# A conv, attention and SwiGLU backbone on eight cores: the order of the opening loads and norms, one unit for a head's context queries, and where attention's last norm and output projection wait

**Profiler page.** How to read it: one execution, slowest core, us unless ns; L and a number is a source line. 1 busy time by engine, 2 the same in 40 slices (tenths; PEclk the granted TensorE clock), 3 DMA queues, 4 the chain that set the end, 5 groups by cost and what they waited for, 6 DMA issues and landing times.

```text
span 2488.3 us, 39685 instructions; the slowest of 8 cores (2481.1 to 2488.3 us)
## 1 busy us (share of the span) xinstructions
PE 2352.5 (95%) x13368; PEld 1178.0 (47%) x13368; DVE 1110.7 (45%) x1653; ACT 1328.1 (53%) x1800; POOL 180.3 (7%) x258
## 2 busy tenths in 40 slices
PE   2899999999999999888899999999899999999997
PEld 1355555555555554544333343333345555555544
DVE  2533536642025412667455677666545531034213
ACT  1433457432135524557899999999866331133222
POOL 1000000100000000234300000000000000000000
PEclk9899999999999999899999999999999999999999
DMA  9644654874336651731222000001045563447522
GB/s 183 152 77 66 128 111 139 169 165 80 58 63 150 143 106 51 161 95 45 54 43 46 16 1 1 1 1 35 14 132 177 111 144 63 74 90 167 121 47 102
DMA packets 105425, 222.89 MB, mean 90 GB/s; under 512 B 15888, under 2 KB 38768, under 8 KB 104848
## 3 DMA queue, kind: packets, MB, share of 16 engines
q0 software_dynamic: 28640, 109.77, 26.6%
q1 hardware_dynamic: 76592, 110.58, 14.0%
HBM read 278.07 MB, written 43.06 MB: 129 GB/s over the span
## 4 chain that ended last, share of the span: by engine, by line
PE 84%; DVE 6%; ACT 4%; DMA 3%; issue 3%; DVEq 0%; POOL 0%; ACTq 0%; SPq 0%; POOLq 0%
PE psum L808 29%; PE psum L1156 11%; PE psum L1174 9%; PE psum L766 8%; PE psum L829 8%; PE psum L748 5%; PE psum L707 3%; PE psum L907 2%; DMA xblk<-x 2%; DVE ntmp L2007 2%; PE psum L1098 2%; PE psum L918 1%; PE psum L949 1%; DMA cw<-cw 1%; PE psum L885 1%
## 5 line engine op out<-in xcount | busy, mean ns | idle before, releaser
L808 PE MATMUL psum<-HB,wgu 128*128 128x512 bf16 (+2 forms) x4224 | 773.1, 343 | 0.0
L1548 ACT ACTIVATE pT<-psum 128x1024 bf16<-128x1024 f32 (+1 forms) x608 | 561.6, 999 | 33.8 <-PE psum L1156 29.8
L808 PEld LDWEIGHTS psum<-HB,wgu 128*128 128x128 bf16 x4224 | 407.9, 97 | 351.1 <-issue 0.4
L1665 DVE SCALAR_TENSOR_TENSOR actb<-psum,fbias,tmpf 128x512 bf16<-128x512 f32 (+1 forms) x264 | 174.6, 661 | 594.4 <-PE psum L808 506.7
L1315 ACT ACTIVATE tmpf<-psum,fbias 128x512 f32<-128x512 f32 (+1 forms) x264 | 160.5, 614 | 335.2 <-PE psum L808 292.9
L2007 DVE RECIPROCAL ntmp<-psum 64x512 f32<-64x512 f32 x80 | 268.4, 3355 | 154.4 <-PE psum L1174 139.4
L766 PE MATMUL psum<-actb,wdb 128*128 128x512 bf16 (+1 forms) x1056 | 196.7, 345 | 0.0
L829 PE MATMUL psum<-actb,wdb 128*128 128x512 bf16 (+1 forms) x1056 | 190.7, 344 | 0.0
L1174 PE MATMUL psum<-pT,VG 128*128 128x512 bf16 (+1 forms) x608 | 177.9, 374 | 4.2 <-DVE QG L2018 4.2
L1174 PE MATMUL psum<-pT,VM 128*128 128x512 bf16 (+1 forms) x608 | 177.5, 373 | 4.1 <-DVE HB L2018 3.8
L1156 PE MATMUL psum<-QG,KG 128*128 128x512 bf16 (+1 forms) x608 | 177.5, 373 | 4.0 <-ACT pT L1548 2.2
(11 more groups left out here) (255 smaller groups left out, 2321.9 us busy)
## 6 DMA issues: line engine op xcount, KB each, us to landing
wgu<-wgu POOLq DMA_DIRECT2D x88, 512.0 KB, 7.0
x_scr<-xblk SPq DMA_DIRECT2D x12, 2048.0 KB, 7.5
xblk<-x_scr SPq DMA_DIRECT2D x12, 2048.0 KB, 14.3
wdb<-wdn POOLq DMA_DIRECT2D x32, 704.0 KB, 9.2
xblk<-x SPq DMA_DIRECT2D x8, 2048.0 KB, 16.1
awby<-ada_w POOLq DMA_DIRECT2D x16, 512.0 KB, 5.3
y<-xblk SPq DMA_DIRECT2D x4, 2048.0 KB, 8.6
awb<-ada_w POOLq DMA_DIRECT2D x13, 512.0 KB, 19.1
```

Of the source, the lines that this page charges most:

```text
L808: i = pe.matmul(ps[b][:, :m], wgu[s][:, kc, half * 128:(half + 1) * 128], HB[gi][:, kc, lt:lt + m], start=(kc == 0), stop=(kc == 7))
L1548: act.activation(pT[u % 4][:, :, :n], psum[:, b:b + 2, :n], AF.Exp, scale=0.125 if HEADS[j][0] == "g" else 96.0 ** -0.5).then_inc(*pe_x.in ...
L1665: dve.scalar_tensor_tensor(actb[:, hc, lt:lt + n], p[:, :n], fbias[:, hc, 1, v:v + 1], tmpf[t_i % 4][:, :n], ALU.add, ALU.mult).then_inc(* ...
```

**Old kernel.**

| what | value |
|---|---|
| runs of the kernel before | 2488.84, 2663.19, 2879.69 us (median 2663.19) |
| the profiled execution's own time | 2489.91 us |
| its span, slowest core (all cores) | 2488.3 us (2481.1 to 2488.3) |
| TensorE busy | 2352.5 us, 95% |
| ScalarE busy | 1328.1 us, 53% |
| VectorE busy | 1110.7 us, 45% |
| mean granted TensorE clock, each core | 0.983 to 0.986 |
| TensorE busy in 0 to 80 us | 31.1 us |
| TensorE busy in 1000 to 1200 us (attention's input projections) | 167.5 us |
| TensorE / ScalarE busy in 1200 to 1400 us (attention) | 193.3 / 190.2 us |
| second block of x: requested, landed | 34.83 us, 24.60 us later |

**Computes.**

```python
def _modulate(h, shift, scale):
    return h * (1.0 + scale[:, None, :]) + shift[:, None, :]
...
        hp = _modulate(_rmsnorm(xp, norm_pre[l, 0]), mp[:, 0], mp[:, 1])
        hs = _modulate(_rmsnorm(xs, norm_pre[l, 0]), ms[:, 0], ms[:, 1])
...
            op = _attn_merge(qc, kc, vc, qm, km, vm, attn_w_out[j])
...
        xp = xp + mp[:, 2][:, None, :] * _rmsnorm(op, norm_post[l, 0])
        fp = _modulate(_rmsnorm(xp, norm_pre[l, 1]), mp[:, 3], mp[:, 4])
        xp = xp + mp[:, 5][:, None, :] * _rmsnorm(_swiglu(fp, ffn_w_gate[l], ffn_w_up[l], ffn_w_down[l]), norm_post[l, 1])
```

**Change tried.** In the front, TensorE takes the sums of squares of the first x block ahead of the four scale products. The second x block is requested when the second shift piece has landed, no longer when the second weight slice has. The last two weight slices are requested once the second x block has landed; the modulation pieces 8 to 12 once the last x block has landed. At k = 0, the shift products and first biases stand ahead of the second block's sums, which now follow the third slice's products (ci = 2); ScalarE and VectorE take the gates of k = 0 in a matching order.

In attention, the two context sequences of a head make one unit of 512 columns: four score products of 256 columns, one exponential over 1024, four value products. In the latent heads' list, these units stand between latent units of single heads. The output projection waits, block by block, for the last head that writes the block, and ScalarE's own wait for the last head is gone. The norm that ends the second feed-forward group (context block 2304) takes its last steps at later ticks, and is drained ahead of the sixth input block of attention instead of the fourth.

```diff
@@ -69,8 +69,8 @@
 
 CLOSE_LAT = dict(start=0, mm0=(0, 0, 0, 2), r0=3, post=_even(5, n=8), sq1=(8, 10, 13, 15), mm1=(11, 13, 16, 18), r1=19,
                  pre=_even(21, n=8, per=2), mod=_even(22, n=8, per=2))
-CLOSE_CTX = dict(start=0, mm0=(0, 0, 0, 2), r0=4, post=_even(8, n=8), sq1=(12, 14, 16, 18), mm1=(20, 22, 24, 26), r1=27,
-                 pre=_even(30, n=8, per=2), mod=_even(31, n=8, per=2))
+CLOSE_CTX = dict(start=0, mm0=(0, 0, 0, 2), r0=4, post=_even(8, n=8), sq1=(12, 14, 16, 18), mm1=(20, 22, 24, 26), r1=29,
+                 pre=_even(44, n=8, per=2), mod=_even(46, n=8, per=2))
 DOWN_SLOT = (2, 0, 1, 6, 4, 5, 3, 7)
 DOWN_ORDER = {0: (0, 1, 2, 3, 6, 4, 5, 7), 1: (4, 5, 0, 1, 2, 3, 6, 7)}
 DOWN_TICKS = {512: (5, 10, 16, 21), 256: (10, 21)}
@@ -107,11 +107,14 @@
 def _heads():
 
 
-    for who in ("g", "m"):
-        for p in range(4):
-            for blk in LAT_BLOCKS[:2] + [None] + LAT_BLOCKS[2:]:
-                for hh in range(2):
-                    yield who, p, 2 * p + hh, blk
+    a, b, c, d = LAT_BLOCKS
+    for p in range(4):
+        for blk in (a, b, None, c, d):
+            for hh in range(2):
+                yield "g", p, 2 * p + hh, blk
+    for p in range(4):
+        for blk, hh in ((a, 0), (a, 1), (b, 0), (None, 0), (b, 1), (c, 0), (None, 1), (c, 1), (d, 0), (d, 1)):
+            yield "m", p, 2 * p + hh, blk
 
 
 HEADS = list(_heads())
@@ -122,11 +125,14 @@
 UNITS = []
 for _j, (_who, _p, _h, _blk) in enumerate(HEADS):
     if _blk is None:
-        for _i, _b in enumerate(CTX_BLOCKS):
-            UNITS.append((_j, 18 + 2 * _i, _b, True, _i == 1))
+        UNITS.append((_j, 18, (NS, 0, 1024, 512, 1), True, True))
     else:
         for _i in range(9):
             UNITS.append((_j, 2 * _i, _blk, _i == 0, _i == 8))
+LAST_HEAD = {}
+for _j, (_who, _p, _h, _blk) in enumerate(HEADS):
+    for _b in CTX_BLOCKS if _blk is None else [_blk]:
+        LAST_HEAD[_b[0]] = _j
 LAST_UNIT = {_u[0]: _n for _n, _u in enumerate(UNITS)}
 FIRST_UNIT = {_u[0]: _n for _n, _u in reversed(list(enumerate(UNITS)))}
 
@@ -737,8 +743,8 @@
                 if l == 0:
                     pe.wait_ge(*z_out[v].at("all"))
                     pe.wait_ge(*yaw.at((3, 4 if v else 0)))
-                elif bi == 0:
-                    pe.wait_ge(*ctw.at(len(HEADS) - 1))
+                else:
+                    pe.wait_ge(*ctw.at(LAST_HEAD[gt]))
                 side.push(norm(job_no[((l, 0), gt)], NORM_AT[gt]), 0)
                 for nch in range(8):
                     b = bk.take(("wo", l, gt, nch), wov, (l, gt, nch))
@@ -838,11 +844,11 @@
 
         pe.wait_ge(*cs_ok.at("ctx"))
         pe.wait_ge(*const_ok.at("all"))
+        for c in range(0, 8, 2):
+            sums(0, 1, c)
         for ng in ADA_SCALE:
             for _ in ada(0, ng):
                 pass
-        for c in range(0, 8, 2):
-            sums(0, 1, c)
 
         def glu_bias(ci):
 
@@ -886,13 +892,14 @@
                                           HB[grp][:, kc, lt:lt + n], start=(kc == 0), stop=(kc == 7))
                     i.then_inc(*cin.inc((who, ci, k)))
                     if (k, ci, half) == (0, 1, 1):
-                        for c in range(0, 8, 2):
-                            sums(1, 1, c)
                         for ng in ADA_FIRST[4:]:
                             for _ in ada(0, ng):
                                 pass
                         glu_bias(0)
                         glu_bias(1)
+                    if (k, ci, half) == (0, 2, 1):
+                        for c in range(0, 8, 2):
+                            sums(1, 1, c)
                     if 0 < k < CONV_STEPS - 1 and (ci, half) in ((0, 1), (1, 0)):
                         for c in (4, 6) if ci else (0, 2):
                             sums(k + 1, 1, c)
@@ -1017,7 +1024,7 @@
 
         pe.wait_ge(*kw_ld.at("all"))
         for bi, (gt, grp, lt, n, v) in enumerate(ATT_BLOCKS):
-            if bi == 3:
+            if bi == 5:
                 side.drain()
             pe.wait_ge(*nh.at((h_key(1, 0, gt), 7)))
             h = QM[grp]
@@ -1133,15 +1140,33 @@
             latent_query(len(ATT_BLOCKS) - 1, who, i_, b)
 
 
+        def context_scores(u, b, who, p, h):
+            for q, (gt, grp, lt, n, v) in enumerate(CTX_BLOCKS):
+                if p == 0 and h == 0:
+                    if who == "g":
+                        pe.wait_ge(*qd.at(("qn", gt, 3)))
+                    else:
+                        pe.wait_ge(*qrow.at(gt))
+                        pe.wait_ge(*qac.at(("qn", gt, 3)))
+                kt, x = ((KG[:, h // 4 * 2 + h % 2, :], QG[grp][:, p, lt:lt + n]) if who == "g" else
+                         (KM[p % 2 * 2 + h % 2][:, :], QM[grp][0:96, h, lt:lt + n]))
+                for i in range(2):
+                    k0 = (18 + 2 * q + i) * 128
+                    m = pe.matmul(ps[b + q][:, 256 * i:256 * i + 256], kt[:, k0:k0 + 128], x, start=True, stop=True)
+            m.then_inc(*sm.inc(u))
+
         def scores(u):
             j, kc, (gt, grp, lt, n, v), first, last = UNITS[u]
             who, p, h, _ = HEADS[j]
             b = bs.take(("S", u), pe_x, u, 2)
             for x in bs.free:
                 pe.wait_ge(*x[0].at(x[1]))
+            if v:
+                context_scores(u, b, who, p, h)
+                return
             if who == "g":
                 if p == 0 and first and h == 0:
-                    pe.wait_ge(*qd.at(("qn", gt, 3) if v else ("QG", gt, 3)))
+                    pe.wait_ge(*qd.at(("QG", gt, 3)))
                 if p == 0 and h == 0 and u == 0:
                     pe.wait_ge(*kdup.at("all"))
                 kt, q = KG[:, h // 4 * 2 + h % 2, :], QG[grp][:, p, lt:lt + n]
@@ -1159,20 +1184,26 @@
         def values(u):
             j, kc, (gt, grp, lt, n, v), first, last = UNITS[u]
             who, p, h, blk = HEADS[j]
-            if first and (blk is not None or gt == CTX_BLOCKS[0][0]):
+            if first:
                 bv.take(("O", j), ctw, j)
                 for x in bv.free:
                     pe.wait_ge(*x[0].at(x[1]))
-            c0 = 0 if blk is not None or gt == CTX_BLOCKS[0][0] else 256
             b = bv.of[("O", j)]
+
+            def vt(k):
+                if who == "g":
+                    return VG[:, k, h // 4 * 64:h // 4 * 64 + 128]
+                return VM[p % 2][:, k, h % 2 * 64:h % 2 * 64 + 128]
+
             pe.wait_ge(*pe_x.at(u))
-            for i in range(2):
-                if who == "g":
-                    vt = VG[:, kc + i, h // 4 * 64:h // 4 * 64 + 128]
-                else:
-                    vt = VM[p % 2][:, kc + i, h % 2 * 64:h % 2 * 64 + 128]
-                m = pe.matmul(ps[b][:, c0:c0 + n], vt, pT[u % 4][:, i, :n], start=(first and i == 0),
-                              stop=((last or blk is None) and i == 1))
+            if blk is None:
+                for q in range(2):
+                    for i in range(2):
+                        m = pe.matmul(ps[b][:, 256 * q:256 * q + 256], vt(kc + 2 * q + i), pT[u % 4][:, q, 256 * i:256 * i + 256],
+                                      start=(i == 0), stop=(i == 1))
+            else:
+                for i in range(2):
+                    m = pe.matmul(ps[b][:, :n], vt(kc + i), pT[u % 4][:, i, :n], start=(first and i == 0), stop=(last and i == 1))
             m.then_inc(*pvm.inc(u))
 
         def latent_kv(p, step):
@@ -1346,6 +1377,14 @@
         rstd(0, 1)
         for k in range(CONV_STEPS):
             more = k + 1 < CONV_STEPS
+            if k == 0:
+                gate(0, 0)
+                gate(1, 0)
+                squares_in(1)
+                gate(2, 0)
+                rstd(1, 1)
+                gate(3, 0)
+                continue
             if more:
                 squares_in(k + 1)
             gate(0, k)
@@ -1547,7 +1586,6 @@
             b = bs.of[("S", u)]
             act.activation(pT[u % 4][:, :, :n], psum[:, b:b + 2, :n], AF.Exp, scale=0.125 if HEADS[j][0] == "g" else 96.0 ** -0.5
                            ).then_inc(*pe_x.inc(u))
-        act.wait_ge(*ctw.at(len(HEADS) - 1))
         wout(1, None)
         ffn(1)
         side.drain()
@@ -1750,6 +1788,18 @@
                 taps(g)
             if k in (2, 3):
                 dve.wait_ge(*z_in[k % 2].at(k - 2))
+            if k == 0:
+                gated(0, 0)
+                gated(1, 0)
+                glu_bias(2)
+                gated(2, 0)
+                glu_bias(3)
+                for c in range(4):
+                    pre(1, c)
+                gated(3, 0)
+                for c in range(4, 8):
+                    pre(1, c)
+                continue
             gated(0, k)
             if k + 1 < CONV_STEPS:
                 pre(k + 1, 0)
@@ -1758,13 +1808,9 @@
             if k + 1 < CONV_STEPS:
                 pre(k + 1, 2)
                 pre(k + 1, 3)
-            if k == 0:
-                glu_bias(2)
             gated(2, k)
```

(7 more changed lines are left out.)

**Predicted.** TensorE's work stays the same, so gains come only where it stands still or another engine paces it. Front 14, projection 6, norm 2 and exponentials 2 sum to 24 us off 2488.84: about 2465 us, range 2446 to 2486.

**After the run.** Run time went down by 1.0%.

The changed kernel took 2464.22 us (median of four runs, 2462.24 to 2752.82). Beside it the kernel before took 2487.51 us in a fourth run. The ratio of the changed kernel to the kernel before is 0.9898, with a 95% interval of 0.9884 to 0.9911: 1.0% or some 25 us faster. The ratio leaves out runs in which the cores of a die were slowed; the median of all four runs of before, 2576.02 us, does not, and is not what the ratio stands on.

A forecast was written before the change was run, and what follows sets the result against it.

The forecast's parts named there:

- the front: Start of the kernel up to the 31-tap conv: less TensorE idling around the second x block, put at 14 us.
- the output projection: At attention's output projection: the 4.7 us wait for the last head's write goes, with part of a clock dip; 6 us.
- attention's last norm: Norm drained later, no longer ahead of attention's fourth input block; of 8.3 us key-norm latencies, mostly their own chain, 2 us.
- the merged context units: Attention, paced by ScalarE: sixteen exponentials of 1024 columns replace 32 of 512, saving 2.6 us at most, taken as 2.
- the first block's sums: In the front: first sums move into a wait for scale pieces, bringing the first scaled block forward by about 4 us.
- The other side: Conv input steps: late-requested weights hold TensorE 20 us or more, giving about 2490 us; over 2% slower given 0.02.

**Why the prediction was right in the sum and wrong in two terms.**

The time was forecast as 2465 us, 24 us under the 2488.84 us of the kernel before. It came at 2464.22 us, a ratio of 0.9898 (0.9884 to 0.9911), or some 25 us. Of the four terms two held (the front and the output projection) and two missed (attention's last norm, forecast too small, and the merged context units, forecast too large). That the sum fits this well is in part luck, as the errors have opposite signs; one of the front's parts, the first block's sums, brought nothing, and the step that failed most is the norm's.

**The main cause: the front, forecast 14 us.** Its end, the first product of the 31-tap conv, came 12.9 us earlier (156.2 to 143.3 us, mean of the cores). With the whole front put back, the conv started at 155.9 us and the kernel took 2475.36 us, 11 us more. So the front is nearly half of the gain. The forecast mechanism was idle time around the second x block: the biases no longer wait for it, and the later loads leave it more of the DMA. Both were there, but either alone would have been nearly enough, which the forecast had not seen. With the order of work at k = 0 put back the conv still started at 143.0 us; with the old requests put back instead, at 146.9; with both put back and only the first sums moved, at 158.2.

The traces show why. The stretch has two steps, the end of block two's norm and from there to the conv. The first needs block two landed and its sums done, and it ended at 83.8 us before, at 78.0 in the changed kernel, at 75.6 with the old order alone put back, and at 74.2 with the old requests alone put back (slowest core of each). Either part shortens it: the requests land block two at 51 to 53 instead of 59 us, and the order takes the shift products and gates out from behind it. The second step took 74.2 us in the kernel before and 74.7 with the old requests alone put back, and 68.2 and 67.1 us in the two with the new requests: the fourth x block then does not share the DMA engines with 2.5 MB of modulation pieces, and lands within 12.1 us of its request instead of 24. In the changed kernel the order's gain in the first step is used up by the third weight slice. Its request is held back until block two has landed, block two's sums stand behind its products, and TensorE waits 10.2 us for it.

The Trainium skill, DMA: Bandwidth & Descriptors, section Issuing engines are not separate DMA queues, says that loads issued by different engines run on the same 16 DMA engines and interleave. By that rule an x block asked for by SyncE slows when GpSimd asks for weights in the same moment; the trace agrees, with 24.45 us for such a block against at most 12.1 us for any x block of the changed kernel.

**Forecast 4 us from the first block's sums: no such gain.** The first scaled block did come 5 us earlier (30.4 instead of 35.0 us), but TensorE then waited longer for later data. With those sums put back alone the conv started 2.0 us later and the time was within the interval of the changed kernel (ratio 0.9895 against 0.9898); with them alone moved, the conv started at 158.2 us, no earlier than the 156.2 of before. Work moved ahead of a wait that sets the end buys only a longer wait.

**The last norm before attention, forecast 2 us: the stretch it stands in got 6.1 us shorter.** This is the step that failed most. The prediction held most of the key norm's waits of 8.3 us for a chain of their own. They were two waits, and in both ScalarE was busy with a deferred norm. The one of 2.3 us stood behind another block's norm, which the change leaves in place, and it is in the changed kernel too. The one of 6.0 us stood behind the norm that was moved. The eight pieces of that norm were scaled on VectorE and shifted on ScalarE between the steps of the third input block, before ScalarE took the logarithm of that block's key norm. The 16 products behind that wait then took 6.30 us instead of 3.58; the granted clock behind it was 0.50 at first. With the norm's old ticks and drain put back alone, the 6.0 us returned, the stretch of the compressed key projection took 67.6 us instead of 59.4, and that up to the first exponential 184.2 instead of 177.6. The kernel took 2468.61 us, 4.4 us more. The row named ScalarE's logarithm as releaser; it did not say what had held ScalarE up, and the chain did. Whether the later ticks would do without the later drain is not shown: the run put both back.

**Attention's merged context units, forecast 2 us: 0.6.** The prediction counted what a merged exponential saves on ScalarE, and the saving is there (561.6 to 558.0 us busy). But ScalarE's idle time rose by 3.9 us. Two short heads side by side outran VectorE, which frees a PSUM bank only after a reciprocal of 3.36 us. The grouped-query half, which keeps the old order, waited 8.4 instead of 4.2 us for it and took 6.0 us longer; the waits account for 4.2 of these. The latent half, where latent units now stand between the two, lost that wait and took 6.3 us less; with its old order put back it took 300.6 instead of 292.5 us, and the kernel 2471.44 us, 7 us more than the changed kernel. All exponentials together then took 601.1 us, against 592.8 before and 592.2 with both changes: without the new order of heads the merging loses time. The forecast left out the consumer behind the units, and did not cost the new order of heads at all.

**The output projection, forecast 6 us: 6.8.** The wait of 4.7 us for the last head's write went, and with it the lower clock behind it. With the waits put back alone, the stretch from the last exponential to the end took 690.4 instead of 684.3 us, and the kernel 2469.27 us.

**The other side,** that later requests would hold TensorE for 20 us or more, did not come: the longest wait for a weight slice is 10.2 us. With the front, the norm and the projection's waits each put back alone, the kernel lost 0.46%, 0.17% and 0.21%, together 0.84 of the 1.02%; the rest lies within the runs' intervals and attention's 0.6 us.

**What to carry to other kernels.**

Two changes that fill the same gap do not add: undo each alone before both are kept, and count the gap once. Where a wait names an engine, follow the chain one step further, to what that engine did instead; here it was deferred work, let in between the steps that TensorE waited for. When units of work are merged, look at the slowest consumer behind them: short heads side by side can outrun the engine that frees their banks, and long units set between them took the wait away here.

**What was not expected of the hardware.**

- With the output projection's wait put back, 4.6 us of TensorE's waiting cost 6.1 us (690.4 against 684.3 us): the first 32 products behind it took 8.58 us instead of 6.91. In the kernel before, the granted clock behind that wait was 0.50, the lower of the two levels (1.2 of 2.4 GHz).
- Exponentials of 1024 per partition last 1.024 us each in the trace, but 592 of them keep ScalarE busy for 558.0 us, 0.943 us each, so consecutive ones overlap by some 0.08 us. The Trainium skill, ScalarE: Activation LUTs, section What ACT_TABLE_LOAD costs, gives about 93 ns for such an overlap; the trace is close, with 81.
- A load of 2 MB took 24.45 us when five weight pieces were asked for in the same moment; in the changed kernel no x block took more than 12.1 us.
